# Decay of the decode states on GpSimd instead of ScalarE, with a later softmax step in one sample

## The diff under test

The function that scales the states moves from ScalarE to GpSimd. There it takes two instructions for each sample, one for each state (128 x 512, with the factors broadcast over each head's 128 columns) instead of eight. GpSimd does sample 0 ahead of the loop, and sample b+1 just ahead of its wait for the maxima of sample b. Ahead of each maximum over the partitions it also gets a small multiplication of the maxima by ones into another tile, and a drain. In sample 1 alone the subtraction of the maximum comes after key sum 6 instead of 4, the exponentials start at key tile 16 instead of 14, the sum of the probabilities comes after key sum 11 instead of 10, and the first context starts at step 57 instead of 54 of 64.

```diff
--- before.py
+++ after.py
@@ -113,10 +113,9 @@
 KEY_BANKS, SKEW = 7, 2
 STEPS = 8 * 2 * PAGES // 4
 ROTARY_AT, ROTARY_ENTRY = 15, 8
-DECAY_AT = 5
 ENTRIES = TILES + 2
-ZERO_AT, CONTEXT_AT, FIRST_CONTEXT_AT = 30, 54, 54
-SHIFT_AT, EXPS_AT, SUM_AT = (4, 4), (14, 14), (10, 10)
+ZERO_AT, CONTEXT_AT, FIRST_CONTEXT_AT = 30, 54, 57
+SHIFT_AT, EXPS_AT, SUM_AT = (4, 6), (14, 16), (10, 11)
 WIDE = 520
 TURN_AHEAD = {7: 0, 8: 1}
 TURN_START = {1: (0, 2), 3: (0, 3), 9: (1, 0), 12: (1, 1), 15: (1, 2)}
@@ -544,6 +543,16 @@
                 for at in range(12):
                     in_chunk(l, at)
 
+                def decay(b):
+                    u = b % 2
+
+                    pool.wait_ge(*st_in[u](l, 32 * (b // 2) + 32))
+                    pool.wait_ge(*g_out(l, 1))
+                    for s, factor in ((0, da[:, b]), (1, gb[:, 0, b])):
+                        st = states[:, u, s, :].rearrange("p (h n) -> p h n", h=4)
+                        ins = nc.gpsimd.tensor_tensor(st, st, factor.unsqueeze(2).broadcast_to([P, 4, P]), ALU.mult)
+                    ins.then_inc(decayed.sem, 1)
+
                 def load_rotary(b, first=0, end=PAGES):
                     u = b % 2
                     places = [pool.value_load(pages[0:1, bass.ds(l * (NB * PAGES) + (b * PAGES + j), 1)],
@@ -561,10 +570,15 @@
                         half = PAGES // 2 * ((at - 15) % 2)
                         load_rotary((at - 15) // 2, half, half + PAGES // 2)
                 nc.gpsimd.partition_all_reduce(sm[:, 0, 32:40], ones[:, 0:8], P, bass.bass_isa.ReduceOp.max)
+                decay(0)
                 for b in range(NB - 1):
                     u = b % 2
+                    decay(b + 1)
+
                     pool.wait_ge(*mx_in(l, b + 1))
-                    nc.gpsimd.partition_all_reduce(sm[:, u, 8:16], sm[:, u, 0:8], P, bass.bass_isa.ReduceOp.max
+                    nc.gpsimd.tensor_tensor(sm[:, u, 56:64], sm[:, u, 0:8], ones[:, 0:8], ALU.mult)
+                    pool.drain()
+                    nc.gpsimd.partition_all_reduce(sm[:, u, 8:16], sm[:, u, 56:64], P, bass.bass_isa.ReduceOp.max
                                                    ).then_inc(mx_all.sem, 1)
                     if b + 2 < NB:
                         load_rotary(b + 2)
@@ -1201,15 +1215,6 @@
                 if q == 3:
                     mem_exps(l, b, u)
 
-            def decay(l, b, u, s, h):
-
-                if s == h == 0:
-                    act.wait_ge(*st_in[u](l, 32 * (b // 2) + 32))
-                st = states[:, u, s, h * P:(h + 1) * P]
-                last = fn(st, st, ACT.Copy, scale=(gb[:, 0] if s else da)[:, b, h:h + 1])
-                if s and h == HEADS - 1:
-                    last.then_inc(decayed.sem, 1)
-
             def save_states(l, b, u):
                 act.wait_ge(*st_new(l, b + 1))
                 for s, name in ((0, "o_ssm_s"), (1, "o_C_s")):
@@ -1223,9 +1228,6 @@
                     key_roots(l, b - 1, 1 - u)
                 for i in range(TILES):
                     square(l, b, i, u)
-                    s, h = divmod(i - DECAY_AT, HEADS)
-                    if 0 <= s < 2:
-                        decay(l, b, u, s, h)
                     if i == 26 and b and b + 1 < NB:
                         query(l, b + 1)
                     q, odd = divmod(i - EXPS_AT[b == 1], 2)
```

## The program it belongs to

```python
# state-space group, one step: h is (8 heads x 64) x 128 per sample
h_new = (jnp.exp(acum[:, -1])[..., None, None] * h
         + jnp.einsum('bjghp,bjgn->bghpn', w_end[..., None] * xc, bc))
# matrix-memory group: cmat is 4 heads x 128 x 128 per sample
c_new = decay[..., None, None] * cmat + jnp.einsum('bshv,bshd->bhvd', w_end[..., None] * vc, kc)
# latent attention over the cache: keys are made from the latents and normalised
k_nope = rms_norm(jnp.einsum('bkr,rhd->bkhd', all_lat, lp['w_uk']), lp['kn_nope_g'])
s = jnp.where(k_pos[None, None, None, :] <= qp[None, None, :, None], s, -jnp.inf)
p = jax.nn.softmax(s, axis=-1).astype(lat.dtype)
ctx = jnp.einsum('bhqk,bkc->bqhc', p, lat)
```

## Baseline

| what | before |
|---|---|
| median of 3 runs | 1219.1 us (1218.98 to 1220.22) |
| profiled execution: its own time, span | 1218.98 us, 1217.3 us |
| PE, PEld busy | 1192.8 us (98%), 1000.6 us (82%) |
| DVE busy | 628.5 us (52%) |
| ACT busy | 488.1 us (40%) |
| POOL busy | 204.6 us (17%) |
| mean granted TensorE clock | 0.992 of full speed |
| chain that ended last | PE 96%, DMA 1%, DVE 1%, ACT 1% |

### Its profile

The page is one execution under the profiler, slowest core; times in us unless marked ns, Lnnn a source line. Parts: engine busy times, 40 slices in busy tenths (PEclk is TensorE's granted clock), DMA queues, the critical chain, the costliest instruction groups (busy, mean ns, idle before and its releaser), DMA issues.

```text
span 1217.3 us, 33157 instructions
## 1 busy us (share of the span) xinstructions
PE 1192.8 (98%) x12636; PEld 1000.6 (82%) x12636; DVE 628.5 (52%) x1837; ACT 488.1 (40%) x1559; POOL 204.6 (17%) x398
## 2 busy tenths in 40 slices
PE   6999999999999999999999999999999999999996
PEld 5887777778888888888888868778789898989885
DVE  2254014456777777772222621164558777777622
ACT  1142124326566666670013212253366666666400
POOL 1110024000022222201111100331002132221010
PEclk9999899999999999999999998999999999999999
DMA  6675334234665555323457543424156555553242
GB/s 214 205 210 170 126 131 131 58 128 139 215 206 193 192 192 192 125 89 122 146 203 189 208 142 138 135 89 133 52 192 207 188 196 191 192 191 111 109 139 87
DMA packets 93828, 191.03 MB, mean 157 GB/s; under 512 B 17067, under 2 KB 52948, under 8 KB 89702
## 3 DMA queue, kind: packets, MB, share of 16 engines
q1 hardware_dynamic: 63430, 108.67, 27.1%
q0 software_dynamic: 25632, 71.85, 18.0%
q10 hardware_dynamic: 4608, 8.39, 1.8%
HBM read 174.93 MB, written 13.93 MB: 155 GB/s over the span
## 4 chain that ended last, share of the span: by engine, by line
PE 96%; DMA 1%; DVE 1%; ACT 1%; issue 0%; DVEq 0%; ACTq 0%; PEldq 0%
PE ps L713 37%; PE ps L604 25%; PE ps L1090 9%; PE ps L741 2%; PE ps L813 2%; PE ps L821 2%; PE ps L639 2%; PE ps L859 1%; PE ps L631 1%; PE ps L959 1%; PE ps L683 1%; PE ps L726 1%; PE ps L658 1%; DMA ring<-in_weights 1%; PE ps L744 1%; PE ps L654 1%
## 5 line engine op out<-in xcount | busy, mean ns | idle before, releaser
L713 PE MATMUL ps<-scr,ring 32*128 32x256 f32 (+1 forms) x4096 | 455.2, 378 | 0.0
L713 PE MATMUL ps<-wk,ring 32*128 32x260 f32 (+1 forms) x2048 | 453.7, 377 | 0.0
L713 PE MATMUL ps<-xc,ring 32*128 32x260 f32 (+1 forms) x2048 | 452.6, 377 | 0.0
L713 PEld LDWEIGHTS ps<-scr,ring 32*128 32x128 f32 x4096 | 401.8, 185 | 14.4
L713 PEld LDWEIGHTS ps<-wk,ring 32*128 32x128 f32 x2048 | 374.4, 185 | 13.9 <-issue 10.3
L713 PEld LDWEIGHTS ps<-xc,ring 32*128 32x128 f32 x2048 | 373.7, 185 | 4.2
L604 PE MATMUL ps<-uT,ring 128*128 128x264 f32 (+1 forms) x1344 | 310.0, 392 | 4.1 <-ACT pt L1259 1.9
L604 PEld LDWEIGHTS ps<-uT,ring 128*128 128x128 f32 (+1 forms) x1344 | 246.1, 190 | 56.2 <-issue 13.4
L554 POOL DMA_DIRECT2D kr<-in_krope x256 | 132.6, 518 | 169.2 <-issue 154.3
L516 POOL DMA_DIRECT2D ring<-in_weights x122 | 66.2, 543 | 545.9 <-PE ps L604 317.0
L1478 DVE TENSOR_REDUCE ssq<-btok 128x4 f32<-128x512 f32 x128 | 87.4, 683 | 86.9 <-ACT btok L1162 84.4
(11 more groups left out here) (346 smaller groups left out, 1346.5 us busy)
## 6 DMA issues: line engine op xcount, KB each, us to landing
ring<-in_weights POOLq DMA_DIRECT2D x120, 512.0 KB, 4.2
lat<-in_lat SPq DMA_DIRECT2D x192, 128.0 KB, 3.4
rows<-rowscr SPq DMA_DIRECT2D x16, 1024.0 KB, 5.4
lat<-in_weights SPq DMA_DIRECT2D x8, 1024.0 KB, 4.9
kr<-in_krope POOLq DMA_DIRECT2D x256, 32.0 KB, 2.0
uT<-in_memk SPq DMA_DIRECT2D x16, 512.0 KB, 5.3
uT<-in_memv SPq DMA_DIRECT2D x16, 512.0 KB, 4.0
pt<-in_lat SPq DMA_DIRECT2D x64, 128.0 KB, 4.5
```

What stands on the lines that cost most here:

```text
L713: last = mm(ps[:, key_bank(b, n % TILES), 0:width], latT[p][rows_, w].rearrange("p g b -> p (g b)"), wkw[w][rows_, first:first + width], s ...
```

## Measured

New time over old: 1.0169, so slower.

The changed kernel takes 1239.6 us (median of 4 runs, 1237.46 to 1241.26), the kernel before 1219.65 us (4 runs, 1218.98 to 1220.22). The ratio is 1.0169, with a 95% interval of 1.0149 to 1.0188: some 20 us slower, outside the predicted range of 1215.5 to 1225.0.

A forecast was written before the change was run, and what follows sets the result against it. TensorE was taken to bound the sample stage: 0 us from ScalarE's side, at most 0.5 us off at the context, and small collisions absorbed, gave 1219.0 us, between 1215.5 and 1225.0.

The forecast's parts named there:

- TensorE bounds the stage, and ScalarE's relief is worth nothing: Sample stage: TensorE, busy 70.00 of 70 us, sets the pace; taking about 50 us off ScalarE gains about 0 us.
- The moved steps of sample 1 cost about nothing: Sample 1's later context: TensorE's single 0.5 us wait for the exponentials may go or stay; at most 0.5 us off.
- The state multiplications fit into GpSimd's idle time of 19.5 us a sample: GpSimd, sample stage: multiplications estimated at 9.4 us a sample, three times ScalarE's 3.1, fit into waits of 19.5 us each.
- The maximum over the partitions still takes 0.36 us and has 6 us to spare: GpSimd's maximum, taking 0.36 us, is delayed by small multiplication and drain; about 6 us remain before VectorE would wait.
- Seven PSUM banks absorb small collisions: Sample stage: small collisions between GpSimd and VectorE are absorbed by seven PSUM banks, adding nothing to the 1219 us.
- The strongest way to a slower time: GpSimd's maximum 7 us late stops VectorE about 1 us in 14 samples: about 1233 us; any slower time, chance 0.22.
- GpSimd's multiplications hold up VectorE: Sample stage: alternative cause of a slower time, GpSimd's multiplications delaying VectorE; given no size or chance of its own.

## Afterwards

### Why the prediction was wrong

The main cause: GpSimd now alternates between two kinds of work, state multiplications and a maximum over the partitions, and 26 of the 28 changes between them left it idle for about 7 to 14 us (the first of either layer fell into a wait for data). At each change its sequencer ran a pair of MODIFY_POOL_CONFIG, 29 pairs in the run where the kernel before had one, and the next instruction, where its data were there, started 5.5 to 12.5 us behind it; ahead of the maxima the drain that the change added stood for 30.5 of the 116.2 us. GpSimd's rounds in layer 1 so took 32.2 us on the mean, where TensorE needs 31.0 us for a sample. The maximum over the partitions came 8.5 to 16.6 us after VectorE's part of it, where VectorE had subtracted it 6.5 to 8.4 us after before; VectorE stood in its queue for it, ScalarE's squares behind VectorE, and TensorE behind those. With no partition maximum (and no drain) among the multiplications every such idle stretch was gone, and the kernel took 1228.78 us; with the state multiplications put back on ScalarE and only a 0.2 us multiplication left in their place the stretches were all there, and the kernel took 1234.24 us against 1220.44 us before. Most of the loss falls at the start of the sample stage of each layer, where long stretches meet: VectorE's holds of 7.45 and 8.65 us, for the second sample's maximum, were followed by 6.6 and 7.2 us of the 20.8 us lost.

Point by point:

- *TensorE bounds the stage, and ScalarE's relief is worth nothing.* Right of the kernel before. ScalarE's busy time fell by 37.6 us (about 50 was forecast, the sum of 128 durations of 0.39 us), and nothing became faster. In the changed kernel GpSimd set the pace of the samples.
- *The moved steps of sample 1 cost about nothing.* Right: alone on the kernel before they took 1220.44 us against 1220.44 us. The wait of 0.5 us for the exponentials did not go, as the sum allowed for: in the changed kernel TensorE waited 3.5 us for them, in six times.
- *The state multiplications fit into GpSimd's idle time of 19.5 us a sample.* This step failed, in both its terms. The 19.5 us was a mean over 14 waits that held one of 67.1 us; where the samples follow each other the wait was 9.0 to 12.6 us (12.13 us at 419.93 us, 9.93 at 450.85, which was among the rows that the prediction had). And what had to fit was not 9.4 us at most but 2.06 us of multiplications, 0.2 us for the small one, and two idle stretches, 18.7 us together in one round (11.39 and 7.34). Some 6 us of that ran beside GpSimd's reading of the page numbers for the rotary loads, which left it idle for 9.0 to 9.7 us behind each maximum before and for 2.7 to 3.3 us now; what was left, with the multiplications some 15 us, was still more than the idle time. The price of the multiplications themselves was well inside the bound.
- *The maximum over the partitions still takes 0.36 us and has 6 us to spare.* This failed too. The instruction took 0.39 us, but VectorE waited 48.8 us for it in 14 holds of up to 8.65 us.
- *Seven PSUM banks absorb small collisions.* Right for small ones: once the samples follow each other, VectorE's holds of 2.1 to 2.8 us cost at most 0.2 us for good. Of a hold of 7.45 us TensorE stood 3.02 us, and the pause then cost about as much again, as the granted clock fell to 0.50 (1.2 GHz) behind it. Clock falls of this kind were not in the sum.
- *The strongest way to a slower time* was named as it happened, GpSimd answering much later "because each maximum follows other kinds of work", and priced at 1233 us; a slower time by any way was given a chance of 0.22. The way was right, its chance and its price too small: 1 us for each of 14 samples was forecast, from a maximum 7 us late, and VectorE stood 3.5 us on the mean (48.8 us in 14), of which 20.8 us reached the end. The profile before had no row in which a maximum followed a multiplication, so 0.36 us was the price of a sequence that the change ended.
- *GpSimd's multiplications hold up VectorE*, the other half of that sentence, hardly happened in the changed kernel: VectorE's updates and products of the states kept their 342 to 344 and 288 ns. Where the idle stretches were taken away it did happen, as the multiplications then fell on the updates: 1228.78 us, and 1220.8 us once they were moved off them.

What stays open: what GpSimd does between the pair and its next instruction, why the drain stood for 6.4 and 7.7 us in the first round of each layer and 1.4 us in the others, and what leaving out the small multiplication and the drain would have saved, which was not tried. Giving VectorE more time at the subtraction did not win the loss back: with the subtraction three key sums later (and the exponentials and the context moved back with it) the kernel took 1263.86 us: TensorE then waited 22.0 us for rotary keys behind the same GpSimd queue, and VectorE still 31.4 us for the maximum.

On the idle stretches the Trainium skill, GPSIMD Engine Reference, section Instruction dispatch, says that the first call of a freshly loaded kernel (a routine of GpSimd's, behind an instruction) costs about 6 us more, measured from MODIFY_POOL_CONFIG on, with no visible instruction in the profile. The trace of the changed kernel agrees in the kind and, ahead of the maximum, in the size, 5.5 to 6.2 us behind that pair; ahead of the multiplications it gives 7.5 to 12.5 us, and it has a pair at every change of kind.

### What to carry to other kernels

Before work is moved to an idle engine, read what it will stand between: a short instruction's time in the profile holds for the order it was measured in, and on GpSimd a partition maximum of 0.36 us came 7 us and more late behind a multiplication. Take the idle time of that engine in the steady rounds, not the mean over the run, and look at how late the waiting engine may get its answer: here 6.5 to 8.4 us, and one stretch was enough to use it up. Small holds were absorbed by the buffers once the samples followed each other (2.1 to 2.8 us here); the large ones stopped TensorE, and the lower clock behind the pause charged it again. When an engine turns up idle for no reason that the profile shows, look at what its sequencer runs there: here a pair of MODIFY_POOL_CONFIG and a drain.

### What the hardware showed that was not expected

A change of kind on GpSimd cost 7 to 14 us of idle time, for a multiplication of 0.2 us as for one of 1.03 us, and it stands behind a pair of MODIFY_POOL_CONFIG on its sequencer. The longest empty stretches are those with busy DMA engines. Stretches of the changed kernel in which GpSimd shows nothing, in pairs, ahead of the state multiplications and ahead of the maximum (stretch, length, GpSimd busy, clock, DMA share, GB/s):

```profile
353.20:364.50 11.30, 0.00 (x0) 1.00 1.05 364
366.80:374.00 7.20, 0.00 (x0) 1.00 0.19 65
419.70:428.70 9.00, 0.00 (x0) 1.00 0.95 351
431.00:438.40 7.40, 0.00 (x0) 1.00 0.37 112
482.10:493.50 11.40, 0.00 (x0) 1.00 0.98 338
495.80:503.20 7.40, 0.00 (x0) 1.00 0.27 85
```

Ahead of the maximum they are 7.2 to 7.4 us at a DMA share of 0.19 to 0.37; ahead of the multiplications 9.0 to 11.4 us at 0.95 to 1.05. The relation is loose: six others ahead of multiplications were 7.6 to 8.7 us long at shares of 0.86 to 0.95. And the kind of work differs with the share: in the run with only the small multiplications one stretch ahead of a multiplication took 8.0 us at 0.43. That something is brought in by the same DMA engines would fit this, but no run shows it, and the profile lists as many DMA packets before as after (93828, 191.03 MB).

The stretch can hide under a wait. In the changed kernel the first state multiplication of layer 1 comes after a maximum, with the pair at 260.3 us, and starts at 293.34 us, with the landing of its data. In the run with only the small multiplications nothing was waited for there, and the same change of kind took 8.04 us.

VectorE's instructions with two operands in SBUF stand still while GpSimd multiplies (2.43 us in place of 0.29, in the run without the maxima), and its single-operand sums do not: 26 of them ran beside the state multiplications of the changed kernel and took 0.64 to 0.69 us, as the others did. The Trainium skill, SBUF — State Buffer, section SBUF: two separate sides, says that such a two-input VectorE instruction and a GpSimd instruction that reads SBUF exclude each other for the full instruction; the trace agrees, with VectorE's instruction standing until GpSimd's two multiplications (376.44 to 378.49 us) were over.
